# Moving latent roots, merged low parts and norm chains, and filling the opening, in a two-block transformer kernel

**Profiler page.** How to read it: one execution, slowest core, us unless ns; L and a number is a source line. 1 busy time by engine, 2 the same in 40 slices (tenths; PEclk the granted TensorE clock), 3 DMA queues, 4 the chain that set the end, 5 groups by cost and what they waited for, 6 DMA issues and landing times.

```text
span 1421.7 us, 24918 instructions
## 1 busy us (share of the span) xinstructions
PE 1365.1 (96%) x10484; PEld 1238.6 (87%) x10484; DVE 840.6 (59%) x1268; ACT 746.2 (52%) x1209; POOL 145.5 (10%) x80
## 2 busy tenths in 40 slices
PE   5999899998999999998999999999999999999998
PEld 2998788998999998997899998999897778687888
DVE  3547865546788876478655476444474535418653
ACT  3466475664645444565666545553554564326562
POOL 0000000101000001000000110000003433134421
PEclk8999999999999999999999999999999999999999
DMA  9955567365799995642844567875542222032330
GB/s 344 367 177 178 180 232 249 121 206 174 240 320 372 358 373 178 221 141 77 295 148 128 162 211 262 304 237 177 177 158 89 68 82 90 30 98 85 124 119 31
DMA packets 194722, 269.54 MB, mean 190 GB/s; under 512 B 5037, under 2 KB 174386, under 8 KB 188338
## 3 DMA queue, kind: packets, MB, share of 16 engines
q1 hardware_dynamic: 194610, 267.94, 56.1%
HBM read 266.87 MB, written 1.05 MB: 188 GB/s over the span
## 4 chain that ended last, share of the span: by engine, by line
PE 79%; DVE 11%; ACT 4%; issue 2%; DMA 2%; SPq 1%; POOL 0%; DVEq 0%; ACTq 0%; POOLq 0%
PE first_dense L1653 13%; PE first_dense L1657 13%; PE first_dense L1655 13%; PE first_dense L991 5%; PE first_dense L994 5%; PE first_dense L993 5%; PE first_misc L238 2%; DVE first_w_lo L539 2%; PE first_dense L1821 2%; PE first_s L1653 2%; PE first_s L1657 2%; PE first_s L1655 2%; DMA first_units<-in_w_ada 2%; ACT first_w_hi L533 1%; PE first_o L1657 1%
## 5 line engine op out<-in xcount | busy, mean ns | idle before, releaser
L539 DVE TENSOR_TENSOR first_w_lo<-first_raw,first_w_hi 128x1024 fp32r<-128x1024 f32 (+2 forms) x304 | 366.4, 1216 | 278.5 <-ACT first_w_hi L533 277.4
L533 ACT ACTIVATE first_w_hi<-first_raw 128x1024 fp32r<-128x1024 f32 (+2 forms) x304 | 313.7, 1041 | 250.2 <-PE first_dense L1657 101.8
L1653 PE MATMUL first_dense<-first_h_parts,first_w_hi 128*128 128x256 f32 x1312 | 375.0, 286 | 3.3 <-DVE first_h_parts L2278 3.3
L1655 PE MATMUL first_dense<-first_h_parts,first_w_hi 128*128 128x256 f32 x1312 | 371.7, 283 | 0.0
L1657 PE MATMUL first_dense<-first_h_parts,first_w_lo 128*128 128x256 f32 x1312 | 371.7, 283 | 0.0
L1653 PEld LDWEIGHTS first_dense<-first_h_parts,first_w_hi 128*128 128x128 f32 x1312 | 252.0, 192 | 13.8 <-issue 9.7
L1655 PEld LDWEIGHTS first_dense<-first_h_parts,first_w_hi 128*128 128x128 f32 x1312 | 252.1, 192 | 0.1
L1657 PEld LDWEIGHTS first_dense<-first_h_parts,first_w_lo 128*128 128x128 f32 x1312 | 252.1, 192 | 0.0
L685 POOL TENSOR_TENSOR first_w_lo<-first_raw,first_w_hi 128x1024 fp32r<-128x1024 f32 x41 | 99.8, 2437 | 414.7 <-ACT first_w_hi L678 414.7
L993 PE MATMUL first_dense<-first_parts,first_w_hi 128*128 128x512 f32 (+1 forms) x400 | 137.2, 343 | 0.0
L991 PE MATMUL first_dense<-first_h_parts,first_w_hi 128*128 128x512 f32 (+1 forms) x336 | 118.3, 352 | 0.9 <-DVE first_w_lo L685 0.9
(11 more groups left out here) (393 smaller groups left out, 2647.7 us busy)
## 6 DMA issues: line engine op xcount, KB each, us to landing
first_raw<-in_w_in SPq DMA_DIRECT2D x78, 1024.0 KB, 5.3
first_raw<-in_w_ff SPq DMA_DIRECT2D x64, 1024.0 KB, 6.9
first_units<-in_w_ada SPq DMA_DIRECT2D x34, 1024.0 KB, 6.7
first_units<-in_w_mod SPq DMA_DIRECT2D x17, 1024.0 KB, 6.7
first_raw<-in_w_out SPq DMA_DIRECT2D x16, 1024.0 KB, 4.9
first_mb<-in_w_ada SPq DMA_DIRECT2D x10, 1024.0 KB, 8.5
first_mb<-in_w_mod SPq DMA_DIRECT2D x7, 1024.0 KB, 7.0
first_raw<-in_w_uq SPq DMA_DIRECT2D x6, 768.0 KB, 4.6
```

What stands on the lines that cost most here:

```text
L533: act.activation(w_hi[g % SPLIT][:, c], raw[g % CHUNK_RING][:, c], ACT.Copy).then_inc(hi_made, 1)
L539: dve.tensor_tensor(w_lo[g % SPLIT][:, c], raw[g % CHUNK_RING][:, c], w_hi[g % SPLIT][:, c].bitcast(F32), ALU.subtract).then_inc(lo_made, 1)
L1653: pe.matmul(out, still[0](t), moving[0](t), start=start and t == n == 0, stop=False, skip_group_check=True)
L1655: pe.matmul(out, still[0](t), moving[1](t), start=False, stop=False, skip_group_check=True)
```

**Starting point.**

| | us |
|---|---|
| median of three | 1423.23 (1421.77 to 1425.67) |
| profiled execution | 1423.53 |
| its span | 1421.7 |
| PE busy | 1365.1 (96%) |
| DVE busy | 840.6 (59%) |
| ACT busy | 746.2 (52%) |
| mean granted clock | 0.989 |

**Computes.**

```python
hdn = modulate(rmsnorm(x, norm1_g), shift1, scale1)
q_lat, c_kv, k_pe, sb_qkv, mb_qkv, gates = split(hdn @ w_in)
q  = rmsnorm(q_lat, q_norm_g) @ w_uq          # 768 wide latent
kv = rmsnorm(c_kv, kv_norm_g) @ w_ukv         # 256 wide latent
o_mla = causal_softmax_attention(q, k, v)     # rotated parts
o_sb  = stick_breaking_attention(q_sb, k_sb, v_sb)
o_mb  = moba_attention(rope(q_mb), rope(k_mb), v_mb)
merged = g_a*(o_mla @ w_o_mla) + g_b*(o_sb @ w_o_sb) + g_c*(o_mb @ w_o_moba)
x = x + gate1 * (merged @ w_out)
hdn = modulate(rmsnorm(x, norm2_g), shift2, scale2)
x = x + gate2 * (square(relu(hdn @ w_ff1)) @ w_ff2)
```

**Patch.**

- LAT_STEP is (14, 15) instead of (12, 15): the query latent's root, scaling and low part come at steps 14, 15 and 16.
- Scores of the first pair of a branch no longer wait for the evacuation of the values' chunks; `values` does.
- A Newton step computes sum/dim + eps as soon as ScalarE's Ln has ended; the sum counts as used one operation later.
- The last pair of tiles of x is squared tile by tile, in each norm of the first block but the first.
- At step 38 VectorE makes each merged low part right after its half of the evacuation, ahead of the weights' low parts.
- The opening has ten extra products of ones with constants, between units 5 to 7 of the modulation and behind them.

```diff
-LAT_STEP = (12, 15)
+LAT_STEP = (14, 15)
...
         def newton(dve, link, sums, r_, dim, eps, guess, used):
-            dve.tensor_scalar(var[:], sums, 1.0 / dim, eps, ALU.mult, ALU.add).then_inc(used[0], 1)
+            dve.wait_ge(log_taken, next(roots))
+            link(dve.tensor_scalar(var[:], sums, 1.0 / dim, eps, ALU.mult, ALU.add))
+            dve.wait_ge(*guess)
+            dve.scalar_tensor_tensor(out=var[:], in0=var[:], scalar=-0.5, in1=r_, ...).then_inc(used[0], 1)
             dve.wait_ge(*used)
-            link(dve.scalar_tensor_tensor(out=var[:], in0=var[:], scalar=-0.5, in1=r_, ...))
...
# sum_squares
                         if t == 6:
+                            pe.wait_ge(tile_squared, 2 * l + (norm == NORM2))
+                        if t == 7:
                             reach(pe, sq_ready, 4 * (norm == NORM2) + 4)
...
# scores
-                        for j in {SB: range(QL), MB: range(MBV, UQ), MLA: ()}[branch]:
+                        for j in {SB: range(SBV), MB: (), MLA: ()}[branch]:
                             wait_evacuated(pe, RING[base + j])
# values
+                    if pair == 0:
+                        for j in {SB: range(SBV, QL), MB: range(MBV, UQ), MLA: ()}[branch]:
+                            wait_evacuated(pe, RING[base + j])
...
# scalar, steps 40 to 43
-                    if WOUT < j <= FF:
+                    if j == FF:
+                        act.wait_ge(tile_ready, 2 * l + 1)
+                        square_tile(6).then_inc(tile_squared, 1)
+                        wait_evacuated(act, RING[base + j - 1])
+                        square_tile(7).then_inc(sq_ready.sem, 1)
+                    elif WOUT < j < FF:
...
# vector
-                    if is_out(j):
+                    if j == WOUT - 1:
+                        for e in range(2):
+                            evacuate_out(j, e)
+                            merged_low(j, e)
+                    elif is_out(j):
                         evacuate_out(j, 0)
                     split_ahead(partial(split_low, dve), base + j, 0)
-                    if is_out(j):
+                    if is_out(j) and j < WOUT - 1:
                         evacuate_out(j, 1)
...
# opening
+                def stay_awake(n):
+                    for _ in range(n):
+                        pe.matmul(o_bank[:, 0:S], ones, k[:, 0:S], start=True, stop=True)
...
-                for i in range(5, 8):
+                pe.wait_ge(ang_ready, 1)
+                for i, spare in ((5, 0), (6, 3), (7, 3)):
+                    stay_awake(spare)
                     start_unit(i)
+                stay_awake(4)
```

More of the change, by code:

```diff
@@ L2 @@
 from functools import partial
+from itertools import count
 import numpy as np
@@ L370, in layers @@
         unit_folded, unit_summed, group_kept = (m.sem(n) for n in ("unit_folded", "unit_summed", "group_kept"))
+        tile_ready, tile_squared = m.sem("tile_ready"), m.sem("tile_squared")
+        log_taken, roots = m.sem("log_taken"), count(1)
         act_link, dve_link = m.sem("act_link"), m.sem("dve_link")
@@ L573, in fold, with newton @@
             done.then_inc(unit_folded, 1)
-        def newton(dve, link, sums, r_, dim, eps, used):
-            dve.tensor_scalar(var[:], sums, 1.0 / dim, eps, ALU.mult, ALU.add).then_inc(used[0], 1)
+        def newton(dve, link, sums, r_, dim, eps, guess, used):
+            dve.wait_ge(log_taken, next(roots))
+            link(dve.tensor_scalar(var[:], sums, 1.0 / dim, eps, ALU.mult, ALU.add))
+            dve.wait_ge(*guess)
+            dve.scalar_tensor_tensor(out=var[:], in0=var[:], scalar=-0.5, in1=r_, op0=ALU.mult, op1=ALU.mult).then_inc(
+                used[0], 1)
             dve.wait_ge(*used)
-            link(dve.scalar_tensor_tensor(out=var[:], in0=var[:], scalar=-0.5, in1=r_, op0=ALU.mult, op1=ALU.mult))
             link(dve.tensor_tensor(var[:], var[:], r_, ALU.mult))
@@ L726, in turn_tensor_behind, with turn_scalar @@
                 last.then_inc(x_summed, 1)
-        def turn_scalar(act, link, step):
+        def turn_scalar(act, link, logged, step):
             if step == CTX_TURN:
@@ L738, in turn_scalar @@
                 act.wait_ge(ctx_summed, 1)
-                link(act.activation(ctx_rstd, ctx_ssq, ACT.Ln, bias=eps_col, scale=1.0 / D))
+                logged(act.activation(ctx_rstd, ctx_ssq, ACT.Ln, bias=eps_col, scale=1.0 / D))
                 act.activation(ctx_rstd, ctx_rstd, ACT.Exp, scale=-0.5).then_inc(ctx_guess, 1)
@@ L769, in turn_vector @@
             if step == CTX_NORM:
-                dve.wait_ge(ctx_guess, 1)
-                newton(dve, link, ctx_ssq, ctx_rstd, D, EPS, (ctx_used, 1))
+                newton(dve, link, ctx_ssq, ctx_rstd, D, EPS, (ctx_guess, 1), (ctx_used, 1))
             if step == CTX_NORM + 1:
@@ L1205, in tensor, with scalar @@
                     turn_out(1)
-            def scalar(act, link):
+            def scalar(act, link, logged):
                 def buffer_free(c2):
@@ L1218, in rstd_start @@
                     reach(act, ssq2_done, norm)
-                    link(act.activation(r_, ssq_, ACT.Ln, bias=eps_col, scale=1.0 / dim))
+                    logged(act.activation(r_, ssq_, ACT.Ln, bias=eps_col, scale=1.0 / dim))
                     act.activation(r_, r_, ACT.Exp, scale=-0.5).then_inc(rstd2_guess.sem, 1)
@@ L1280, in norm_first @@
                     act.wait_ge(both_summed, 1)
-                    link(act.activation(x_rstd, both_ssq, ACT.Ln, bias=tiny_col, scale=1.0 / D))
+                    logged(act.activation(x_rstd, both_ssq, ACT.Ln, bias=tiny_col, scale=1.0 / D))
                     act.activation(x_rstd, x_rstd, ACT.Exp, scale=-0.5).then_inc(both_guess, 1)
@@ L1286, in norm_between @@
                         act.wait_ge(before["summed"], s + 1)
-                        link(act.activation(r_, (misc, t_bank[1])[s][:, 0:S], ACT.Ln, bias=eps_col, scale=1.0 / D))
+                        logged(act.activation(r_, (misc, t_bank[1])[s][:, 0:S], ACT.Ln, bias=eps_col, scale=1.0 / D))
                         act.activation(r_, r_, ACT.Exp, scale=-0.5).then_inc(squared.sem, 1)
@@ L1311, in scalar @@
                     act.wait_ge(x_summed, 1)
-                    link(act.activation(rstd[:], x_ssq, ACT.Ln, bias=eps_col, scale=1.0 / D))
+                    logged(act.activation(rstd[:], x_ssq, ACT.Ln, bias=eps_col, scale=1.0 / D))
                     act.activation(rstd[:], rstd[:], ACT.Exp, scale=-0.5).then_inc(x_guess, 1)
@@ L1402, in newton2 @@
                 def newton2(norm, dim, r_, v_, ssq_):
+                    dve.wait_ge(log_taken, next(roots))
+                    link(dve.tensor_scalar(v_, ssq_, 1.0 / dim, EPS, ALU.mult, ALU.add))
                     reach(dve, rstd2_guess, norm)
-                    dve.tensor_scalar(v_, ssq_, 1.0 / dim, EPS, ALU.mult, ALU.add).then_inc(ssq2_used.sem, 1)
+                    dve.scalar_tensor_tensor(out=v_, in0=v_, scalar=-0.5, in1=r_, op0=ALU.mult, op1=ALU.mult).then_inc(
+                        ssq2_used.sem, 1)
                     reach(dve, ssq2_used, norm + (2 if l else 0))
-                    link(dve.scalar_tensor_tensor(out=v_, in0=v_, scalar=-0.5, in1=r_, op0=ALU.mult, op1=ALU.mult))
                     link(dve.tensor_tensor(v_, v_, r_, ALU.mult))
@@ L1558, in vector @@
                 if l == 0:
-                    dve.wait_ge(both_guess, 1)
-                    newton(dve, link, both_ssq, x_rstd, D, EPS * EPS, (both_used, 1))
+                    newton(dve, link, both_ssq, x_rstd, D, EPS * EPS, (both_guess, 1), (both_used, 1))
                     dve.wait_ge(amp2_ready, 1)
@@ L1563, in vector @@
                     x_lows()
-                    dve.wait_ge(x_guess, 1)
-                    newton(dve, link, x_ssq, rstd[:], D, EPS, (x_used, 1))
+                    newton(dve, link, x_ssq, rstd[:], D, EPS, (x_guess, 1), (x_used, 1))
                     scale_x(0)
@@ L1571, in vector @@
                     link(last)
-                    reach(dve, squared, 1)
-                    newton(dve, link, misc[:, 0:S], x_rstd, D, EPS, (ssq2_used.sem, ssq2_used.left + 1))
+                    newton(dve, link, misc[:, 0:S], x_rstd, D, EPS, (squared.sem, squared.left + 1),
+                           (ssq2_used.sem, ssq2_used.left + 1))
                     x_tiles()
-                    reach(dve, squared, 2)
-                    newton(dve, link, t_bank[1][:, 0:S], ctx_rstd, D, EPS, (ssq2_used.sem, ssq2_used.left + 2))
+                    newton(dve, link, t_bank[1][:, 0:S], ctx_rstd, D, EPS, (squared.sem, squared.left + 2), (ssq2_used.sem, ssq2_used.left + 2))
                     for t in range(KT // 2):
@@ L1912, in tensor, with scalar, square_tile @@
                         turn_tensor_behind(pe, j - FF)
-            def scalar(act, link):
+            def scalar(act, link, logged):
                 def square_pair(i):
```

(39 more changed lines are left out.)

**Outcome.** Change in run time: +1.1%.

The changed kernel takes 1439.59 us (median of four, 1438.84 to 1440.19) against 1423.77 us (1421.77 to 1425.67) for the kernel before: a ratio of 1.0109, 95% interval 1.0097 to 1.0121, so 15.8 us slower. Its profiled execution took 1439.0 us, its span is 1437.2 us and its mean granted clock 0.985.

The account below looks back on a forecast made before the run. It took TensorE, busy 96% of the span, to bound the kernel. Its terms, -2 - 1.6 - 4 - 0.5 + 4, made about -4 us, so 1419 us, between 1405 and 1428.

Parts of the forecast that it names:

- the new wait: Start of step 15: the key-value latent's squares wait until VectorE's query root, at the end of step 14, has read its sum.
- about 5.5 us of idle TensorE per layer, 11 in all: Step 15: size of TensorE's wait, with VectorE's rotation and half a split starting once chunk 14 and its evacuation are done.
- with the same loss of clock behind it: Behind the step 15 wait: lost clock as behind each vanished stick-breaking pair 3 wait, about 2.5 us each.
- the way to slower: Steps 15 to 17: stall of 8 us a layer, and chunk 17 also waits for the query latent's low parts: 1430 us.
- This part costs 4 us: Latent roots at steps 14 and 15: the new stall outweighs the vanished 7.1 us of waits, costing 4 us net.
- The other parts: Savings forecast outside the latent roots: opening 2 us, scores 1.6, norm chains 4, merged low parts 0.5.
- filling products: Opening, 32-40 us: extra products should hold the clock at its upper level; VectorE then paces the stage, so 2 us saved.
- norm chains: Four norms: squares by tile and a root starting during the Exp shorten gaps of 7.8 us, and more behind; 4 us saved.
- merged low parts: Merged low parts made first: VectorE then stands before ScalarE's high part, so only 0.5 of 3.3 us comes back.

**Why the prediction was wrong.**

It forecast 1419 us, about 4 us faster; the kernel became 15.8 us slower. A step is the work on one chunk of weights, and each engine goes through the steps in its own time. The main cause is one constant: moving the query latent's root from step 12 to step 14. TensorE's sum of the key-value squares at step 15 waits until VectorE has read the query's sum from the same bank of PSUM, and that reading now stands at the end of step 14. TensorE idles 9.9 and 10.9 us there in the two layers, and 3.5 us a layer for the query's low parts behind it. With the root put back at step 12 and all else kept the kernel takes 1416.4 us; with this move alone on the kernel before, 1443.9 us; with the move kept but the second sum in a bank of its own, 1418.3 us.

- **That the new wait arises, and where.** Right: TensorE stops at the start of step 15, and the wait ends 0.1 us after the operation that counts the query's sum as used.
- **Its size, "about 5.5 us of idle TensorE per layer, 11 in all".** This is the step that failed. It measured 9.9 and 10.9 us, 20.8 in all. The prediction let VectorE begin the rotation of the moba keys as soon as chunk 14 and its evacuation were done. VectorE was a step behind: when TensorE stopped at 660.8 us in layer 1 it still had a low part, the last stick-breaking pair and another low part to do, and began the rotation at 666.8. From there to the release it took 4.8 us, near the forecast; the 6.0 us ahead of it were left out (5.0 in layer 0). The kernel before already showed the lag: its TensorE began the squares of step 15 at 652.77 us and its VectorE the rotation of step 14 at 665.42, 12.65 us later, about 6.2 us of it in work that the move leaves in place. At 659 to 663 us TensorE waited there for the same pair's work on VectorE, which itself had waited 2.91 us for ScalarE.
- **What follows the wait, "with the same loss of clock behind it".** For the clock about right: behind the new wait the products start 0.21 us apart instead of 0.12 for some 3.5 and 4.2 us, a loss of about 1.5 and 1.8 us (estimates from these starts) where 2.5 was taken. But a second wait follows, and the sum had nothing for it. While TensorE stood still it freed no buffer, so VectorE then went idle 5.5 and 5.8 us for one that chunk 15 frees, the query's low parts came late, and chunk 17 waited 3.5 us a layer, 6.9 in both. Behind it the products are slow again for some 5.9 and 2.9 us, about 3.9 us lost (an estimate in the same way). This wait stood only in the way to slower, priced at 1430 us with 8 us a layer for the first. In idle time alone: 20.8 + 6.9 - 7.1 of the wait that vanished = 20.6 us, of the 21.0 us that the changed kernel falls behind the kernel before around those waits. Against the 11 us of the forecast it is 27.7 us of new idle time, 16.7 more; the forecast missed by 20.6.
- **"This part costs 4 us".** Alone on the kernel before, the move cost 19.1 us, and 23.2 us inside the changed kernel.
- **The other parts, 8.1 us together (2, 1.6, 4 and 0.5).** Right in sum, in part by luck, as the parts missed both ways: all but the move gave 8.4 us. The waits of the first products behind the norms fell from 7.8 to 4.8 us in four, but 1.9 of that came with the filling products: without them that wait is 2.5 us again. So the norm chains' own share of it is 1.1 us; what they gave behind that wasn't run by itself. The merged low parts gave more than the 0.5 us forecast, 3.3 to 1.7 us of wait. The filling products, forecast at 2 us, gave about 1.0 us at chunk 8 and 1.4 to 2.4 us in the whole time, and they lifted the granted clock from 0.50 to 1.00.

**What to carry to other kernels.**

When an operation that frees a shared bank or buffer is moved in one engine's program, look for the engine that waits for it, and price the wait from where the releasing engine really stands in its queue at that moment, not from when its inputs are ready. Then follow the waiting engine's own releases: if it frees buffers for the engine that held it up, part of the stall can be paid a second time. A change of many parts needs each part tried by itself: here 8 us of gains were hidden by one constant that cost 23.

**What the runs showed of the hardware.**

Ten small products lifted the granted clock from 0.50 to 1.00 over 32 to 40 us, and layer 0 gained only about 1 us by it at chunk 8. In that stretch VectorE was busy 6.51 of 8 us and the DMA share was 1.01, so it was likely not TensorE's clock alone that set the pace; no run separates the two.

Behind a wait of 10.93 us the products of 128x256 start 0.21 us apart for about 4 us and 0.12 us apart after that.
